# Token row numbers computed earlier; only filled expert slots moved by DMA

## The edit

The VectorE operations that rank the experts and give each token its two row numbers are placed ahead of the low split of weight quarter 1; only the inverse of the ranking stays between the splits. The table in DRAM holds a pair for each slot: the token, and the output row of token and choice; slots that nobody fills hold 1 << 20. Gathers of inputs are given a bound so that such slots are skipped. Outputs are no longer stored as blocks but scattered with an indirect DMA to the two rows of their token, again with empty slots skipped, and fetched at the end by plain loads. The doubling of the row numbers for half rows, which VectorE did in expert 1 after a wait for the table, is done on GpSimd. The bound and target rows of the overflow path change in the same way.

```diff
+TOKENS = 4 * P
+NOBODY = 1 << 20
...
-        idx_exp = sb("idx_exp", [P, NE], I32)
-        idx_few = sb("idx_few", [P, NE], I32)
+        idx_exp = sb("idx_exp", [P, NE, 2], I32)
+        idx_few = sb("idx_few", [P, NE, 2], I32)
+        tok_pair = sb("tok_pair", [P, 2, 4, 2], I32)
...
-        ys_dram = nc.dram_tensor("ys_dram", (P * NE, D), F32, kind="Internal").ap()
-        ys_over = [nc.dram_tensor(f"ys_over{l}", (P * NE * OVER_BLOCKS[l], D), F32, kind="Internal").ap()
-                   for l in range(DEPTH)]
+        ys_dram = nc.dram_tensor("ys_dram", (2 * TOKENS, D), F32, kind="Internal").ap()
...
-            pool.memset(zero_i, 0).then_inc(zero_ready, 1)
+            pool.memset(zero_i, NOBODY).then_inc(zero_ready, 1)
...
-                pool.wait_ge(routed, 5 * l + 4)
+                pool.wait_ge(routed, 4 * l + 2)
                 for tb in T:
                     for i2 in range(2):
                         pool.indirect_dma_start(row_tok_of[l][:, :], bass.IndirectOffsetOnAxis(ap=idx_tok[:, i2, tb:tb + 1], axis=0),
-                                                tok_id[:, tb:tb + 1], None).then_inc(scattered, 16)
+                                                tok_pair[:, i2, tb, :], None).then_inc(scattered, 16)
...
-                pool.dma_start(idx_exp[:, :], first_rows).then_inc(idx_loaded, 16)
+                pool.dma_start(idx_exp.rearrange("p e i -> p (e i)"), first_rows).then_inc(idx_loaded, 16)
                 for half in range(2):
-                    pool.dma_start(idx_few[FEW * half:FEW * (half + 1), :], first_rows[0:FEW, :]).then_inc(idx_loaded, 16)
+                    pool.dma_start(idx_few[FEW * half:FEW * (half + 1), :, :].rearrange("p e i -> p (e i)"),
+                                   first_rows[0:FEW, :]).then_inc(idx_loaded, 16)
                 pool.wait_ge(idx_loaded, 48 * (l + 1))
+                nc.gpsimd.tensor_scalar(idx_few[:, :, :], idx_few[:, :, :], 2.0, upper, ALU.mult, ALU.add).then_inc(halved, 1)
+                pool.wait_ge(halved, l + 1)
                 pool.wait_ge(weighed, 2 * l + 2)
-                ys_rows = ys_dram.rearrange("(p m) n -> p m n", p=P)
                 h2_halves = h2_of[l].rearrange("t (h n) -> (t h) n", h=2)
-                ys_beyond = ys_over[l].rearrange("(p m) n -> p m n", p=P)
-                if l + 1 == DEPTH:
-                    nc.gpsimd.memset(ys[:, 1, :], 0.0).then_inc(zero_rows, 1)
-                    pool.wait_ge(zero_rows, 1)
-                    pool.dma_start(ys_rows[:, rank_at(l, NE - 1), :], ys[:, 1, :]).then_inc(zero_rows_stored, 16)
+                ys_halves = ys_dram.rearrange("t (h n) -> (t h) n", h=2)
+                last_row = len(T) * P - 1
                 for e in range(2, NE + 2 if l + 1 < DEPTH else NE + 1):
                     if e < NE:
                         pool.wait_ge(xt_mm, banks_before(l, e - 1))
                         r = rank_at(l, e)
                         if wide(l, e):
                             pool.indirect_dma_start(xs[:, e % 2, :], None, h2_of[l][:, :],
-                                                    bass.IndirectOffsetOnAxis(ap=idx_exp[:, r:r + 1], axis=0))\
-                                .then_inc(xs_loaded[e % 2], 16)
+                                                    bass.IndirectOffsetOnAxis(ap=idx_exp[:, r, 0:1], axis=0),
+                                                    bounds_check=last_row, oob_is_err=False).then_inc(xs_loaded[e % 2], 16)
                         else:
-                            pool.wait_ge(routed, 5 * l + 5)
                             pool.indirect_dma_start(xs[:, e % 2, 0:CH], None, h2_halves,
-                                                    bass.IndirectOffsetOnAxis(ap=idx_few[:, r:r + 1], axis=0))\
+                                                    bass.IndirectOffsetOnAxis(ap=idx_few[:, r, 0:1], axis=0),
+                                                    bounds_check=2 * last_row + 1, oob_is_err=False)\
                                 .then_inc(xs_loaded[e % 2], 16)
                     if e == 2 and l + 1 < DEPTH:
...
                     if wide(l, e - 2):
-                        pool.dma_start(ys_rows[:, r, :], ys[:, e % 2, :]).then_inc(ys_stored[e % 2], 16)
+                        pool.indirect_dma_start(ys_dram[:, :], bass.IndirectOffsetOnAxis(ap=idx_exp[:, r, 1:2], axis=0),
+                                                ys[:, e % 2, :], None, bounds_check=2 * TOKENS - 1, oob_is_err=False)\
+                            .then_inc(ys_stored[e % 2], 16)
                     else:
-                        for half in range(2):
-                            pool.dma_start(ys_rows[0:FEW, r, half * CH:(half + 1) * CH],
-                                           ys[FEW * half:FEW * (half + 1), e % 2, 0:CH]).then_inc(ys_stored[e % 2], 16)
+                        pool.indirect_dma_start(ys_halves, bass.IndirectOffsetOnAxis(ap=idx_few[:, r, 1:2], axis=0),
+                                                ys[:, e % 2, 0:CH], None, bounds_check=4 * TOKENS - 1, oob_is_err=False)\
+                            .then_inc(ys_stored[e % 2], 16)
...
-                def gather_end(done):
+                def outputs(i2, tb):
+                    return ys_dram[i2 * TOKENS + tb * P:i2 * TOKENS + (tb + 1) * P, :]
+
+                def load_end(done):
 
                     for k, tb in enumerate(T):
                         for i2, got in ((0, end_a), (1, end_b)):
-                            pool.indirect_dma_start(got[:, k, :], None, ys_dram[:, :],
-                                                    bass.IndirectOffsetOnAxis(ap=idx_tok[:, i2, tb:tb + 1], axis=0),
-                                                    bounds_check=P * NE - 1, oob_is_err=False)\
-                                .then_inc(o["got"] if done else got_loaded[k], 16)
+                            pool.dma_start(got[:, k, :], outputs(i2, tb)).then_inc(o["got"] if done else got_loaded[k], 16)
...
+                key, rank, few, held = (rt4[:, i, 0:NE] for i in range(1, 5))
+                iota = const[:, K_EXP:K_EXP + NE]
+                wins = rt[:, 2:6, :].rearrange("p a b -> p (a b)").rearrange("p (i j) -> p i j", i=NE)
+
+                def along(a):
+                    return a.unsqueeze(1).broadcast_to([P, NE, NE])
+
+                def across(a):
+                    return a.unsqueeze(2).broadcast_to([P, NE, NE])
+
+                link(nc.vector.scalar_tensor_tensor(out=key, in0=rows_in, scalar=float(NE),
+                                                    in1=const[:, K_ORD:K_END], op0=ALU.mult, op1=ALU.add))
+                link(TT(wins, along(key), across(key), ALU.is_gt))
+                link(nc.vector.tensor_reduce(rank, wins, AX.X, ALU.add))
+                if "N" in KINDS[l]:
+                    link(nc.vector.tensor_scalar(few, rank, KINDS[l].count("W") - 0.5, float(P - FEW), ALU.is_gt, ALU.mult))
+                    link(nc.vector.scalar_tensor_tensor(out=r16(13), in0=r16(11), scalar=FEW - 0.5,
+                                                        in1=few.unsqueeze(1).broadcast_to([P, nt, NE]), op0=ALU.is_gt,
+                                                        op1=ALU.mult))
+                    link(TT(r(11), r(11), r(13), ALU.add))
+                link(nc.vector.scalar_tensor_tensor(out=r16(12), in0=r16(11), scalar=float(NE),
+                                                    in1=rank.unsqueeze(1).broadcast_to([P, nt, NE]), op0=ALU.mult,
+                                                    op1=ALU.add))
+                if OVER_BLOCKS[l] > 1:
+                    link(nc.vector.tensor_scalar(r(13), r(11), float(-P), 0.0, ALU.add, ALU.max))
+                    link(nc.vector.scalar_tensor_tensor(out=r(12), in0=r(13), scalar=float(m_over - NE), in1=r(12),
+                                                        op0=ALU.mult, op1=ALU.add))
+                for blk in range(2, OVER_BLOCKS[l] + 1):
+                    link(nc.vector.tensor_scalar(r(13), r(11), float(blk * P), float(NE - P * m_over), ALU.is_ge,
+                                                 ALU.mult))
+                    link(TT(r(12), r(12), r(13), ALU.add))
+                link(nc.vector.scalar_tensor_tensor(out=r(12), in0=r(12), scalar=1.0, in1=r(9), op0=ALU.add,
+                                                    op1=ALU.mult))
+                link(nc.vector.tensor_reduce(rt1[:, 2, 0:nt], r16(12), AX.X, ALU.max))
+                link(nc.vector.tensor_reduce(rt1[:, 3, 0:nt], r16(12), AX.X, ALU.add))
+                link(TT(rt1[:, 3, 0:nt], rt1[:, 3, 0:nt], rt1[:, 2, 0:nt], ALU.subtract))
+                for i2 in range(2):
+                    nc.vector.tensor_scalar(idx_tok[:, i2, 0:nt], rt1[:, 2 + i2, 0:nt], -1.0, None, ALU.add)\
+                        .then_inc(routed, 1)
+
                 def ranks():
...
                     link(TT(wins, along(rank), across(iota), ALU.is_equal))
                     link(TT(wins, wins, along(iota), ALU.mult))
```

(65 more changed lines are left out.)

69 lines of the change are left out of this document (25 added, 44 removed).

## The program it belongs to

```python
aff = jax.nn.sigmoid(tok @ w_router)
e_idx = best group * 4 + top 2 in that group      # two experts for each token
w_sel = aff[e_idx] / sum(aff[e_idx])
...
xs = tok_pad[row_tok].reshape(n_blk, 128, D_MODEL)   # rows of each expert, padded
hb = silu(xb @ w_gate[e]) * (xb @ w_up[e])           # 1024 x 1024 each
ys = hb @ w_down[e]
out = zeros.at[row_tok].add(ys * row_w[:, None])
```

## The kernel as it stood

| what | value |
|---|---|
| median of 3 runs | 2019.55 us (2018.14 to 2020.39) |
| profiled execution, its own time | 2016.35 us |
| its span | 2014.7 us |
| TensorE busy | 1868.1 us (93%) |
| VectorE busy | 1399.0 us (69%) |
| ScalarE busy | 895.1 us (44%) |
| GpSimd busy | 205.3 us (10%) |
| moved by DMA | 625.18 MB, mean 310 GB/s |
| share of the chain that ended last | TensorE 66%, VectorE 14%, DMA 13%, ScalarE 4% |

### One profiled run, no edit

One profiled execution on the slowest core, in us unless ns is written; L12 is line 12 of the kernel. 1 busy time (PEld: TensorE's weight loads), 2 busy tenths in 40 slices (PEclk: granted clock), 3 DMA queues, 4 the chain that ended last, 5 costly groups with the idle time before them and its releaser, 6 DMA issues.

```text
span 2014.7 us, 22793 instructions
## 1 busy us (share of the span) xinstructions
PE 1868.1 (93%) x8776; PEld 1351.6 (67%) x8776; DVE 1399.0 (69%) x1568; ACT 895.1 (44%) x969; POOL 205.3 (10%) x270
## 2 busy tenths in 40 slices
PE   7999999999999899899998999999998899889886
PEld 3787557778877578576666577677875456545654
DVE  4775689988688578576666988777685346534656
ACT  2323623223347466564546454344464335423543
POOL 3000110111032000000000300000030000000001
PEclk9999999999999999999999999999999999999999
DMA  9766427657379999999999778186699999999996
GB/s 348 268 235 240 132 72 225 242 211 287 139 256 377 397 390 410 394 410 389 408 389 408 284 255 263 47 338 230 243 355 387 394 402 396 403 391 384 389 403 223
DMA packets 180687, 625.18 MB, mean 310 GB/s; under 512 B 14223, under 2 KB 16411, under 8 KB 173536
## 3 DMA queue, kind: packets, MB, share of 16 engines
q1 hardware_dynamic: 150648, 503.62, 65.9%
q0 software_dynamic: 26976, 115.29, 16.0%
q10 hardware_dynamic: 2952, 4.77, 0.6%
HBM read 595.32 MB, written 29.35 MB: 310 GB/s over the span
## 4 chain that ended last, share of the span: by engine, by line
PE 66%; DVE 14%; DMA 13%; ACT 4%; issue 2%; POOL 1%; SPq 1%; ACTq 0%; DVEq 0%; POOLq 0%
PE bank L2655 56%; DMA ring<-in_w_exp_down_dram 6%; PE bank L3139 6%; DVE work L1781 4%; DVE w_lo L1781 3%; PE bank L2665 3%; DVE ring L1781 2%; DMA work<-hp_dram 2%; ACT w_hi L1636 2%; DVE m_lo L1781 1%; DMA work<-in_w_mod_dram 1%; DMA ring<-in_w_mod_dram 1%; PE bank L2928 1%; POOL row_tok L1150 1%; DMA x<-in_ctx_dram 1%
## 5 line engine op out<-in xcount | busy, mean ns | idle before, releaser
L1781 DVE TENSOR_TENSOR w_lo<-ring,w_hi 128x2048 fp32r<-128x2048 f32 x252 | 573.9, 2290 | 273.3 <-ACT w_hi L1636 272.8
L1636 ACT ACTIVATE w_hi<-ring 128x2048 fp32r<-128x2048 f32 x252 | 482.2, 1919 | 276.8 <-PE bank L2655 160.2
L2655 PE MATMUL bank<-w_hi,xsT_hi 128*128 128x512 f32 x672 | 265.3, 395 | 12.1 <-DVE w_lo L1781 11.9
L2655 PE MATMUL bank<-w_lo,xsT_hi 128*128 128x512 f32 x672 | 263.3, 392 | 0.0
L1358 ACT ACTIVATE m_hi<-ring 128x1024 fp32r<-128x1024 f32 (+1 forms) x128 | 129.9, 1031 | 264.4 <-PE bank L2655 212.0
L2655 PE MATMUL bank<-w_hi,xsT_lo 128*128 128x512 f32 x672 | 208.1, 391 | 0.0
L2655 PE MATMUL bank<-w_hi,hexpT_hi 128*128 128x512 f32 x336 | 145.1, 432 | 57.0 <-DVE w_lo L1781 57.0
L2655 PE MATMUL bank<-m_lo,hT_hi 128*128 128x512 f32 (+1 forms) x496 | 187.0, 377 | 0.0
L1781 DVE TENSOR_TENSOR m_lo<-ring,m_hi 128x1024 fp32r<-128x1024 f32 (+1 forms) x128 | 148.5, 1187 | 55.0 <-ACT m_hi L1358 53.6
L3139 PE MATMUL bank<-ring,mixed 128*64 128x512 f32 x704 | 159.4, 601 | 19.6 <-DMA ring<-in_w_exp_up_dram 19.6
L2655 PE MATMUL bank<-m_hi,hT_hi 128*128 128x512 f32 (+1 forms) x448 | 171.3, 382 | 6.4 <-DVE m_lo L1781 4.8
(11 more groups left out here) (325 smaller groups left out, 2759.1 us busy)
## 6 DMA issues: line engine op xcount, KB each, us to landing
ring<-in_w_exp_gate_dram SPq DMA_DIRECT2D x128, 1024.0 KB, 9.8
ring<-in_w_exp_up_dram SPq DMA_DIRECT2D x128, 1024.0 KB, 8.8
ring<-in_w_exp_down_dram SPq DMA_DIRECT2D x128, 1024.0 KB, 9.8
ring<-in_w_in_dram SPq DMA_DIRECT2D x44, 1024.0 KB, 7.6
work<-in_w_mod_dram POOLq DMA_DIRECT2D x40, 1024.0 KB, 5.7
work<-hp_dram SPq DMA_DIRECT2D x54, 256.0 KB, 4.6
ys_dram<-work POOLq DMA_DIRECT2D x21, 512.0 KB, 7.0
work<-mod_dram POOLq DMA_DIRECT2D x8, 1024.0 KB, 10.1
```

The costliest lines, as they stand in the source:

```text
L1636: nc.scalar.activation(w_hi[:, n % N_SPLIT, :], raw(i), ACT.Copy).then_inc(hi_done, 1)
L1781: return nc.vector.tensor_tensor(o, a, b, op)
L2655: return nc.tensor.matmul(o, a, b, start=first, stop=last)
```

## Expected

The prediction took the sixteen DMA engines to bound both expert stages (busy share 1.01 and 1.00), so dropped bytes save time. Its terms, 16 + 9 + 3 = 28 us less, gave 1992 us, range 1979 to 2012.

## Measured

Faster: a run takes 1.3% less time than it did.

The changed kernel takes 1994.65 us (median of 4 runs, 1993.23 to 1996.95) against 2019.97 us for the kernel before beside it: 25.3 us less, ratio 0.9874 with a 95% interval of 0.9857 to 0.9891. Its profiled execution took 1993.94 us with a span of 1992.2 us, 22.5 us less than the span before.

The account below looks back on a forecast made before the run.

Parts of the forecast that it names:

- The bytes of layer 1: Layer 1's expert stage: 8.2 MB of gathers and stores go, 20 us at 2.5 us per MB, taken as 16 us.
- The bytes of layer 0: Layer 0's expert stage: 13.6 MB of gathers and stores become 7.9, 14 us at the same price, taken as 9 us.
- The start of layer 0: Start of layer 0's experts: scatters begin some 11 us earlier, the 4.17 us wait for the table goes; taken as 3 us.
- The start of layer 1: Start of layer 1's experts: no gain, since the wait for the table was absent there.
- The way to a slower kernel that was feared: Both stages: skipped slots keep descriptors, GpSimd's work delays each by some 4 us, giving 2027 us; chance of slower 0.07.

## Looking back

### Why the prediction was right, and where its steps were not

The forecast was 1992 us in a range of 1979 to 2012, with 0.87 for faster; 1994.65 us were measured. It had three terms: 16 us from fewer bytes in layer 1, 9 us from fewer bytes in layer 0, 3 us from the earlier row numbers at the start of layer 0, and nothing at the start of layer 1. The sum of 28 us was near the measured 25.3, the terms were not.

**Main cause.** Two things made the kernel faster, of about the same size. One is the start of the expert stages: row numbers ahead of the second weight split and no wait of VectorE for the table. With these alone the kernel took 2006.6 us where the kernel before took 2022.3, and the start of layer 0 fell from 72.3 to 63.9 us, that of layer 1 from 52.8 to 50.9. The other is the bytes of layer 1: with skipping and scattering alone the kernel took 2006.1 us against 2018.4, and layer 1 from expert 2 on fell from 486.9 to 475.2 us; with only layer 1's old transfers put back into the changed kernel it was 486.7 us again.

**The bytes of layer 1 (16 us forecast, 11 measured): right direction, size too high.** The count was good, 8.2 MB forecast and 8.07 gone. The price was not: 30 us of engine time for 12.00 MB is what the transfers occupied, 2.5 us per MB, and each MB gave back 1.37 us. Time was gained only where TensorE waits for weights. A narrow expert takes a weight quarter in 1.8 us where a load brings one in 2.6 us, and so empties the ring of buffers, and the loads that refill it are waited for: six such loads on the chain took 77.6 us before and 68.2 us after, and TensorE's waits for loads fell from 18.0 to 10.6 us. In the ten microseconds from the issue of each of these loads the gathers and stores moved 4.74 MB before and 1.42 MB after, so 3.3 of the 8.07 MB counted; with the old transfers put back it was 4.74 MB and 77.2 us again. Another 3.7 of the 11.1 us are TensorE's busy time, 434.1 against 430.4 us. A kernel with the old transfers and early row numbers showed 430.7 us too, so it is open how much of that comes from the bytes.

**The bytes of layer 0 (9 us forecast, none measured): this step failed.** The forecast said that the engines bound both stages because their busy share was 1.01 and 1.00, and took that share for a limit. Layer 0 from expert 2 on took 477.9 us before and 478.8 us after at 12.3 and 6.9 MB of gathers and stores, and 480.1 us with the old transfers put back. The busy share went from 1.01 to 1.00 while the rate fell from 400 to 389 GB/s. With three wide experts in four TensorE sets the pace, the ring is full by the time of the narrow one and the engines stand nearly empty: TensorE waited only 1.6 us for loads in the whole stretch before and 2.3 us after. The time is TensorE's 451 us and the refill of the ring after each narrow expert, and four such loads took 39.0 us before and 40.1 us after. The dropped bytes hardly touched these refills: in the ten microseconds behind the issue of the four loads the gathers and stores moved 2.79 MB before and 2.26 MB after. Before, 0.42 to 0.47 MB of them went in the 5 us ahead of each of the first three loads, while the engines had gaps. After, nothing had moved by then, though the scattered store was issued about as early (3.2 against 3.7 us ahead of the load), and all of it fell behind the load.

**The start of layer 0 (3 us forecast, 8.4 measured): sized too low.** The forecast saw the wait of 4.17 us for the table and the operations moved into idle time, and thought most of it would be lost. It gave nothing for the small operations leaving their place between the first splits. In the kernel before, TensorE stood still for 3.0 us behind them and for 1.8 us behind the wait for the table; in the changed kernel it stood still for 0.4 us in the whole stretch. The gather for expert 2 hangs on the same table: with the doubling taken off VectorE alone the transposes of expert 2 waited 0.8 us for it, the 3.0 us stayed, and the start fell by only 2.05 us. The other 3.8 us are TensorE's own busy time, 63.5 instead of 67.4 us for the same 330 products: in the kernel before the mean granted clock was 0.89 in the 15 us behind the stop of 2.53 us (585 to 600 us) and 0.89 again behind the stop of 1.82 us (615 to 630 us), some of it at the lower of the two levels, and 1.00 between them. In the changed kernel it was 1.00 throughout.

**The start of layer 1 (nothing forecast, 2.0 us measured): missed.** There was no wait for the table in layer 1, but VectorE was the limit between the first splits: the chain of waits ran through its splits and the small operations between them from 1450.8 to 1476.4 us. About 2.7 us of those operations now stand in front of the second split, where VectorE had waited before, for 1.4 and 1.2 us.

**The way to a slower kernel that was feared**, descriptors that cost as much when they are skipped and a GpSimd that falls behind, did not come about: the queue's share fell with its MB, from 6.0% for 11.80 MB to 2.2% for 3.73 MB in layer 1, and no engine was seen waiting for GpSimd's 25 us of extra work.

So the price of a byte was too high in both layers, that of the early row numbers too low, and the errors cancelled; that the sum came out near the measured time is luck. By the measured prices the same argument would have given 11 + 0 + 8 + 2 = 21 us, with the remaining few microseconds of the median in no stretch that the change explains.

The Trainium skill says in "Perfetto Trace Analysis", section "Identifying the Most-Contended Engine", that DMA should be judged by throughput and not by occupancy, because sixteen engines make occupancy misleading. This case's traces agree: a share of 1.01 at 400 GB/s and of 1.00 at 389 GB/s, in stretches of 477.9 and 478.8 us.

### What to carry to other kernels

Before bytes are priced at the engines' time, find the loads for which somebody waits and count the bytes that move beside them: 3.3 of 8.07 MB in one layer here, 0.5 of 5.5 MB in the other. Fine slices of the rate show the gaps where a ring of buffers is full; bytes saved ahead of such a gap gave nothing. Look also at when the new transfers will move: one that starts later can leave a gap in which it was free. When an engine waits for a table or a list of indices, follow everything else that hangs on that table before the wait is priced; taking away the visible wait alone may bring up the next one. Small dependent operations are free in an idle stretch and can hold up TensorE between two splits that feed it.

### What the runs showed of the hardware that was not expected

- The mean busy share of the DMA engines was 1.00 to 1.01 in stretches whose rate was 387 to 401 GB/s, although single slices of 0.5 us fell to 57 GB/s and less in them. A share of 1.00 over a long stretch did not mean that every slice was full.
- With empty slots skipped, the queue of gathers and stores kept about its number of packets (3493 with the old transfers, 3440 with the new ones, in layer 0 from expert 2 on) and lost bytes and share (12.34 MB and 6.5% against 6.87 MB and 3.7%). Its share of the engines' time went with the bytes and not with the number of packets.
- A plain store of an output block issued 3.7 us ahead of a load found 0.47 MB moved on its queue in the 5 us ahead of that load. With a scattered store issued 3.2 us ahead it was nothing. Plain ones landed in 5.8 us, scattered ones in 8.1 us (medians).
- GpSimd took 14.9 to 23.7 us to issue the same eight scatters of row numbers in layer 0, in different kernels.
- The doubling of row numbers for half rows took 0.23 us on VectorE for 128x16 elements. On GpSimd the same form took 0.28 us in one kernel and 3.92 us in another, and 2.35 us for 128x32; spans on GpSimd are rough in this profile.
